# Expert down projection of a two-block transformer: plain fp32, two column halves of the array

**Profiler page.** One profiled execution on the slowest core, in us unless ns is written; L12 is line 12 of the kernel. 1 busy time (PEld: TensorE's weight loads), 2 busy tenths in 40 slices (PEclk: granted clock), 3 DMA queues, 4 the chain that ended last, 5 costly groups with the idle time before them and its releaser, 6 DMA issues.

```text
span 2107.8 us, 23713 instructions
## 1 busy us (share of the span) xinstructions
PE 2036.5 (97%) x9256; PEld 1576.7 (75%) x9256; DVE 1371.9 (65%) x1899; ACT 1076.8 (51%) x1569; POOL 153.7 (7%) x115
## 2 busy tenths in 40 slices
PE   8999999989999889999999999999989999999998
PEld 6888887856878668888888887776776666776665
DVE  5443544476666866544344465657789898999997
ACT  5222223354445454423122344645678888888884
POOL 0000000000000001000000000000012112222230
PEclk9999999999899899999999999999989999999999
DMA  6433333347444114333333332211459999999997
GB/s 199 146 98 104 93 100 76 81 62 70 56 62 82 60 38 142 100 92 99 92 100 99 90 100 70 60 50 46 170 180 400 398 397 398 401 400 397 394 396 275
DMA packets 289720, 351.69 MB, mean 167 GB/s; under 512 B 14768, under 2 KB 228784, under 8 KB 289600
## 3 DMA queue, kind: packets, MB, share of 16 engines
q1 hardware_dynamic: 280080, 326.43, 49.0%
q0 software_dynamic: 9520, 23.66, 3.1%
HBM read 337.71 MB, written 20.45 MB: 170 GB/s over the span
## 4 chain that ended last, share of the span: by engine, by line
PE 87%; DVE 8%; ACT 3%; issue 1%; DMA 0%; SPq 0%; DVEq 0%; ACTq 0%
PE bank L181 86%; PE bank L184 2%; ACT p L187 1%; DVE PTL L193 1%; DVE y L193 0%; ACT wH L187 0%; DVE score L199 0%; DVE p L196 0%; DVE st L205 0%; DVE score L217 0%; DVE gt L193 0%; DMA stage<-w_gate 0%; ACT T L187 0%; DVE olL L193 0%; ACT rr L187 0%
## 5 line engine op out<-in xcount | busy, mean ns | idle before, releaser
L181 PE MATMUL bank<-hH,wH 128*128 128x512 f32 x1104 | 444.5, 403 | 11.6 <-DVE stage0L L193 9.6
L181 PE MATMUL bank<-hL,wH 128*128 128x512 f32 x1104 | 437.1, 396 | 0.0
L187 ACT ACTIVATE wH<-stage 128x1024 fp32r<-128x1024 f32 (+3 forms) x284 | 283.4, 1007 | 108.5 <-PE bank L181 84.7
L181 PEld LDWEIGHTS bank<-hH,wH 128*128 128x128 f32 x1104 | 212.6, 193 | 61.0 <-DVE stage0L L193 9.6
L181 PEld LDWEIGHTS bank<-hL,wH 128*128 128x128 f32 x1104 | 212.6, 193 | 45.7 <-issue 1.9
L187 ACT ACTIVATE w_moe<-stage_moe 128x1024 fp32r<-128x1024 f32 x196 | 203.1, 1054 | 23.6 <-DMA stage_moe<-w_gate 11.4
L181 PE MATMUL bank<-w_moe,xS 128*128 128x512 f32 x374 | 151.1, 404 | 0.0
L181 PE MATMUL bank<-hidH,wH 128*128 128x512 f32 x352 | 137.4, 390 | 2.1 <-DVE stage3L L193 0.9
L181 PE MATMUL bank<-hidL,wH 128*128 128x512 f32 x352 | 137.0, 389 | 0.0
L187 ACT ACTIVATE hidH<-hf 128x512 fp32r<-128x512 f32 x44 | 27.8, 632 | 188.8 <-DVE hf L193 188.8
L226 POOL DMA_INDIRECT pair_results<-yo,pair x30 | 82.6, 2755 | 377.2 <-PE bank L181 339.1
(11 more groups left out here) (586 smaller groups left out, 4637.3 us busy)
## 6 DMA issues: line engine op xcount, KB each, us to landing
stage_moe<-w_down SPq DMA_DIRECT2D x92, 512.0 KB, 12.3
stage<-w_up SPq DMA_DIRECT2D x88, 512.0 KB, 8.3
stage_moe<-w_gate SPq DMA_DIRECT2D x88, 512.0 KB, 11.7
stage<-w_gate SPq DMA_DIRECT2D x84, 512.0 KB, 6.0
stage_moe<-w_up SPq DMA_DIRECT2D x84, 512.0 KB, 12.9
stage<-w_in SPq DMA_DIRECT2D x58, 512.0 KB, 4.5
stage<-w_down SPq DMA_DIRECT2D x52, 512.0 KB, 10.8
pair_results<-zero POOLq DMA_DIRECT2D x8, 512.0 KB, 2.9
```

Of the source, the lines that this page charges most:

```text
L181: return self.e.matmul(*a, **k) if self.e is not None else Nothing()
L187: return self.e.activation(*a, **k) if self.e is not None else Nothing()
```

**Old kernel.**

| what | value |
|---|---|
| median of three runs | 2108.29 us |
| the profiled execution: its own time, as its span | 2107.8 us |
| busy: TensorE, VectorE, ScalarE | 97%, 65%, 51% |
| expert blocks on TensorE | from about 1565 to 2095 us, one each 16.5 us |
| TensorE, VectorE, ScalarE busy in 1800 to 1900 us | 100.00, 90.02, 83.99 us, granted clock 1.00 |
| loads in 1800 to 1900 us | 400 GB/s |
| loads of the pair results issued | 2077.5 to 2082 us |

**Reference program.**

```python
def expert_block(args):
    xb, e = args                       # xb: 64 rows x 1024
    hid = jax.nn.silu(xb @ w_gate[e]) * (xb @ w_up[e])   # 64 x 512
    return hid @ w_down[e]             # 64 x 1024
...
y = jnp.sum(y_buf[dest].reshape(T, TOP_K, D) * weights[..., None], axis=1)
```

**Change tried.** All four units of a down projection stay as they landed and are multiplied in plain fp32, so the split of their weights and of the hidden tile goes. The output's first 512 columns are written to partitions 0 to 63 of one PSUM bank and the last 512 to partitions 64 to 127 of the same bank, which places them in the two column halves of the array; before, they went to partitions 0 to 63 of two banks. VectorE's copy of the second half waits for ScalarE's copy of the first.

```diff
-            M.hS = [pair([128, 3, BLK], "hS") for _ in range(2)]
 ...
             def down(n):
                 s = Step("down", n=n)
-                s.banks = [banks.take(("yo", n, c)) for c in range(2)]
-                s.units = [unit([(0, source(n)("w_down_2", j, 1))], 1, 1024, ("mm", "dn", n, j, 1), j == 3) for j in range(4)]
+                s.bank = banks.take(("yo", n, 1))
+                s.units = [unit([(0, source(n)("w_down_2", j, 1))], 1, 1024, ("mm", "dn", n, j, 1), True) for j in range(4)]
 ...
                     elif s.kind == "down":
-                        pe.wait_ge(*after("hS", n))
+                        pe.wait_ge(*after("mhid", n))
+                        free(s.bank)
                         for j, u in enumerate(s.units):
-                            if u.whole:
-                                pe.wait_ge(*after("land%d" % u.raw.at, u.i))
-                            else:
-                                pe.wait_ge(*after("w_lo", u.i))
+                            pe.wait_ge(*after("land%d" % u.raw.at, u.i))
                             for c in range(2):
-                                if j == 0:
-                                    free(s.banks[c])
-                                o, at = s.banks[c].t[0:BLK, :], slice(512 * c, 512 * c + 512)
-                                if u.whole:
-                                    t = pe.matmul(o, hF[n % 2][:, j * BLK:j * BLK + BLK], u.F[:, 0, at], start=False, stop=j == 3)
-                                else:
-                                    t = mm3(o, [y[:, j, :] for y in hS[n % 2]], (u.H[:, 0, at], u.L[:, 0, at]), j == 0, False)
-                                t.then_inc(*did("mm", "dn", n, j, c))
+                                pe.matmul(s.bank.t[BLK * c:BLK * c + BLK, :], hF[n % 2][:, j * BLK:j * BLK + BLK], u.F[:, 0, 512 * c:512 * c + 512],
+                                          start=j == 0, stop=j == 3).then_inc(*did("mm", "dn", n, j, c))
 ...
-                    elif s.kind == "split_hid":   # ScalarE
-                        act.wait_ge(*after("mhid", n))
-                        if n >= 2:
-                            act.wait_ge(*after("mm", "dn", n - 2, 2, 1))
-                        act.activation(hS[n % 2][0][:, :, :], hF[n % 2][:, 0:3 * BLK].rearrange("p (k n) -> p k n", k=3), ACT.Copy).then_inc(*did("hSh", n))
 ...
-                    elif s.kind == "split_hid":   # VectorE
-                        dve.wait_ge(*after("hSh", n))
-                        low(hS[n % 2][1][:, :, :], hF[n % 2][:, 0:3 * BLK].rearrange("p (k n) -> p k n", k=3), hS[n % 2][0][:, :, :]).then_inc(*did("hS", n))
 ...
+                            dve.wait_ge(*after("yo", n, 0))
+                            dve.tensor_copy(rows_of_block(n)[:, 512:1024], s.bank.t[BLK:2 * BLK, :]).then_inc(*did("yo", n, 1))
```

More of the change, by code:

```diff
@@ L1395, in moe @@
                     project(n + 1, 1, 0)
-                add(Step("split_hid", n=n))
                 if n + 1 < NB:
@@ L1439, in build @@
         R = M3.R
-        xS, hF, hS, yo, xt, hb, ei = M3.xS, M3.hF, M3.hS, M3.yo, M3.xt, M3.hb, M3.ei
+        xS, hF, yo, xt, hb, ei = M3.xS, M3.hF, M3.yo, M3.xt, M3.hb, M3.ei
         def rows_of_block(n):
@@ L2322, in expert_steps @@
                         act.wait_ge(*after("mm", "dn", n, 3, 0))
-                        act.activation(rows_of_block(n)[:, 0:512], s.banks[0].t[0:BLK, :], ACT.Copy).then_inc(*did("yo", n, 0))
+                        act.activation(rows_of_block(n)[:, 0:512], s.bank.t[0:BLK, :], ACT.Copy).then_inc(*did("yo", n, 0))
                         if n == NB - 1:
                             act.wait_ge(*after("mm", "dn", n, 3, 1))
-                            act.activation(rows_of_block(n)[:, 512:1024], s.banks[1].t[0:BLK, :], ACT.Copy).then_inc(*did("yo", n, 1))
+                            act.activation(rows_of_block(n)[:, 512:1024], s.bank.t[BLK:2 * BLK, :], ACT.Copy).then_inc(*did("yo", n, 1))
                     elif s.kind == "barrier":
@@ L2949, in expert_steps @@
                             dve.wait_ge(*after("mm", "dn", n, 3, 1))
-                            dve.tensor_copy(rows_of_block(n)[:, 512:1024], s.banks[1].t[0:BLK, :]).then_inc(*did("yo", n, 1))
+                            dve.wait_ge(*after("yo", n, 0))
+                            dve.tensor_copy(rows_of_block(n)[:, 512:1024], s.bank.t[BLK:2 * BLK, :]).then_inc(*did("yo", n, 1))
                     elif s.kind == "onehot":
```

**Predicted.** The prediction took the transfers, not TensorE, to bound the expert stage, with the steady part unchanged. A gain of 10 us at the end gave 2098 us; it predicted 2099 us, range 2090 to 2125.

**After the run.** Change in run time: -0.23%.

The changed kernel took 2102.43 us (median of 19 runs, 2096.73 to 2106.90), the kernel before 2108.27 us on the same chips (19 runs, 2101.77 to 2112.00): 5.8 us less by the medians. The ratio is 0.9977, 95% interval 0.9968 to 0.9986, so the gain is small, 3 to 7 us, but clear of the noise. The profiled execution has a span of 2100.9 us.

What follows compares the result with a forecast made beforehand.

Steps and rivals of the forecast that it cites:

- Halves of the array side by side: Down projection on TensorE: fp32 passes in two column halves overlap, taking about 3.7 us a block, 2.4 us less.
- Transfers as the limit: Expert stage: the transfers, full at 397 to 400 GB/s, and not TensorE, are what the stage cannot beat.
- The steady part stays: Middle of the expert stage: TensorE gets ahead of the loads by 2.4 us per block, yet the pace stays.
- The gain at the end: End of expert stage: last pair results land near 2087 us, not 2091; last sum ends near 2088, not 2098.4.
- The strongest way to the other side: Expert blocks: fp32 halves do not overlap, 1.3 to 1.6 us more on each of 32, about 2152 us; slower 0.26.
- The term of the sum: The forecast's one saving, 10 us at the end of the expert stage, giving 2098 us.

**Why the prediction held, and where a step of it was off.**

**Main cause of the measured outcome.** The change takes 2.5 us of TensorE's work off each of the 32 expert blocks (the down projection takes 3.6 us in place of 6.12), which is 80 us in all, and 74 of them are hidden: the weights of a block arrive no faster than before (399 GB/s before, 400 after) and the transfers now set the pace alone. This is shown by loading only half of each down unit, 1 MB less of the 6.6 MB that a block moves by an estimate from rate and period, with TensorE's passes kept: before the change that left the time where it was (ratio 1.0002, 0.9983 to 1.0022), after it the time fell from 2102.4 to 2031.8 us, with TensorE busy without a gap again at 14.1 us a block. Before, TensorE's work and the transfers were level: in the middle of the stage a block took 16.5 us with TensorE never idle, and 16.6 us once the transfers pace it; taking away either one alone brings almost nothing. The 5.8 us that remain come from the two ends of the stage. Its first two periods take 5.0 us less, of which the middle gives 3.1 back, and its last two, when the last weights are landing, take 4.5 us less, so that VectorE begins the last sums 8.5 us earlier (in the profiled pair, 6.0 us by the stage's own count). There the sums wait for loads, and 4.4 us are left at the end of the stage.

**Halves of the array side by side: right.** The prediction took 3.7 us for the down projection if the column halves overlap. With both output halves in the same 64 partitions, and so in the same column half, the passes took 7.01 us, side by side 3.59 us. The overlap was argued from halves of rows in the attention, and could only be argued; that measurement showed it. The Trainium skill (TensorEngine Tiling (Array Packing), Key Properties) says that different tiles can run matmuls in parallel; by that rule the trace agrees, 7.01 to 3.59 us, in plain fp32 with 512 columns moved.

**Transfers as the limit: right for the time after, too short for the time before.** The prediction said that the transfers and not TensorE are what the stage cannot beat. That holds after the change. Before it TensorE stood just as firmly: with only half of each down unit loaded the kernel did not speed up at all. The time of a load to landing, which grew from 8.5 to 13.1 us during the stage, fits two nearly level limits, TensorE freeing buffers a little faster (16.5 us a block) than they were filled (16.6 us).

**The steady part stays: right.** The prediction kept the pace of the blocks, and it stayed: 16.5 us before, 16.6 us after. The transfers moved 400 GB/s with loads landing after 16.4 us, 399 GB/s with 12.7 us. More loads in flight brought nothing.

**The gain at the end: the step that was off.** The prediction took 10 us: the loads of the pair results would follow right behind the last weights, landed at 2076 us, and the last of them would land near 2087 us in place of about 2091. But the last weights move at the pace of the transfers, which the prediction itself kept. Counted from the start of the expert stage they landed after 522.6 us before and 522.8 us after (2080.5 and 2078.1 us in the profiles). The loads of the pair results were issued at 519.7 us before and at 520.9 us after, and the last landed after 533.3 and 534.8 us. Right behind the last weights they would end near 533 us, an estimate: they are 4.2 MB, 10.5 us at 400 GB/s, and that is where they ended before. To end sooner they would have had to move beside the last weights, whose rate falls from 400 to some 50 GB/s over 8 us, and for that they wait for the store of block 29's result. Starting this store 5 us earlier in the stage left its landing at 520.3 us in place of 520.8, because the instruction that issues it took 6.75 us in place of 2.21, and the time stayed (ratio to before 0.9974 against 0.9977). So the last sum, which before waited for TensorE's last hidden tile, is now held by transfers and ends 4.6 us earlier in the stage, not 10. The term of the sum is 5.8 us where 10 was put; the sum gave 2098 and the prediction said 2099 us, and it became 2102.4 us. The 5.0 us gained in the first two periods had no term in the prediction.

**The strongest way to the other side: right in kind, too dear.** Without overlap the prediction saw 2152 us. With both outputs in the same half the kernel took 2132.2 us. A pass of plain fp32 takes 0.438 us in a row of 16, and the 0.465 us used came from a group of 4. The two groups, 7.01 us for 16 and 1.86 us for 4, together give an estimate of 0.43 us a pass and 0.14 us once a group.

**What stays open.** Why GpSimd took 6.75 us to issue the store of block 29 when it was started early, and 2.21 us otherwise, was not isolated. VectorE worked without a gap beside the long one, but also beside the 1.18 us of the kernel before. The Trainium skill (DMA: Bandwidth & Descriptors, Queues, rings and completion order) says that a DMA engine's semaphore increment lands only after every earlier write of that engine, across its queues. By that rule a store would wait for weights ahead of it; from the end of its issue it landed after 4.6 to 4.7 us in all three kernels, so the rule does not account for the difference. With the down units half loaded in the changed kernel, where the last weights land before the store does, it was 2.0 us; whether this rule or plain queueing makes the rest of the 4.6 us, no run here tells. Whether the column halves would overlap just so with the two outputs in two banks, and whether the three products in split form could gain from column halves too, was not tried.

**What to carry to other kernels.**

When an engine is busy without a gap and the transfers are full too, cut the loads in a throwaway variant before and after making the engine faster: 1 MB less for each block changed nothing before (1.0002) and took 71 us off after, which showed both limits in two runs. Compare periods in the middle of the stage: the mean over all 31 fell from 16.3 to 16.1 us here, while the middle went from 16.5 to 16.6. If both are level, an improvement of one is worth only what it changes at the ends of the stage, until the other is relieved. Two plain fp32 matmuls with 64 output rows each can share the array by its column halves if their outputs go to the two halves of the partitions, and then take about half the time (3.59 us for what took 7.01).

**What the runs showed of the hardware.**

- Plain fp32 matmuls of 128 rows, 64 columns held and 512 moved: two records each, 0.438 us a record in one half of the array (7.01 us for 16), 0.224 us a record in two halves (3.59 us for 16), at a granted clock of 1.00. Sharing made them 1.95 times as fast, almost the full 2.
- The last weights trickle in. In the changed kernel the transfers of 2062 to 2080 us, in 40 slices of 0.45 us, fall from full to about a tenth over 8 us, and the load issued last took 16.0 us to land. The rate is full again once the loads of the pair results are issued (2076.17 us):

```profile
GB/s 419 410 401 401 410 419 419 401 410 419 419 346 319 300 300 300 264 237 191 164 191 173 219 182 191 164 91 46 55 46 55 55 55 164 91 355 400 419 419 364
```

- The instruction with which GpSimd issues the indirect store of block 29 took 1.18 us before the change, 2.21 us after it and 6.75 us when started 5 us earlier in the stage; the store landed 4.6 to 4.7 us after its end each time.
- TensorE's clock now dips in the stage. The stretch of 1800 to 1900 us of the changed kernel has a mean granted clock of 0.96 where it was 1.00. After TensorE stood 2.46 us waiting for an input tile, 1799.0 to 1801.5 us has a granted clock of 0.50, the lower of the two levels, 1.2 GHz, and single passes start 0.42 us apart in place of 0.23. It is a consequence of the waits and not the limit: with the shorter loads TensorE hardly waited and the clock was 1.00.

```profile
1800.00:1900.00 100.00, 90.07 (x439) 61.82 (x438) 68.29 (x68) 64.27 (x80) 18.83 (x12) 0.96 1.03 401
```

```profile
1798.79 0.79 PE L181 MATMUL bank<-wH,xS 128*128 128x512 f32 x1 [2.46 <-DVE xS L193]
...
1799.81 0.63 PE L181 MATMUL bank<-wH,xS 128*128 128x512 f32 x1
1800.23 0.63 PE L181 MATMUL bank<-stage_moe7L,xS 128*128 128x512 f32 x1
...
1802.15 0.39 PE L181 MATMUL bank<-wH,xS 128*128 128x512 f32 x1
1802.38 0.40 PE L181 MATMUL bank<-stage_moe9L,xS 128*128 128x512 f32 x1
```

```profile
1799.00:1801.50 2.50, 2.50 (x6) 1.93 (x7) 2.45 (x2) 2.11 (x2) 0.00 (x0) 0.50 1.02 405
```
